# Sample recurrent states read twice: rounded copies for the read-out, fp32 states updated later, inside the MLP

**Profiler page.** How to read it: one execution, slowest core, us unless ns; L and a number is a source line. 1 busy time by engine, 2 the same in 40 slices (tenths; PEclk the granted TensorE clock), 3 DMA queues, 4 the chain that set the end, 5 groups by cost and what they waited for, 6 DMA issues and landing times.

```text
span 904.6 us, 17013 instructions; the slowest of 8 cores (895.4 to 904.6 us)
## 1 busy us (share of the span) xinstructions
PE 830.9 (92%) x6005; PEld 523.1 (58%) x6005; DVE 478.4 (53%) x902; ACT 370.5 (41%) x787; POOL 172.0 (19%) x229
## 2 busy tenths in 40 slices
PE   1588999999979899978799999999999999999996
PEld 1356687677666668745354565455446545654864
DVE  1365897587787877683352545244524533442422
ACT  3257874545757667531321433044213312311321
POOL 3110143343245542310001201100110021002001
PEclk9979999999998999989899999999999999999999
DMA  8999904957985731899985302210311012002101
GB/s 153 191 196 193 210 25 109 227 163 144 246 268 141 209 114 58 165 182 162 180 177 191 139 1 71 94 47 1 106 58 47 25 47 93 1 1 72 46 1 47
DMA packets 26864, 104.10 MB, mean 115 GB/s; under 512 B 3702, under 2 KB 4214, under 8 KB 22044
## 3 DMA queue, kind: packets, MB, share of 16 engines
q0 software_dynamic: 6336, 42.04, 27.6%
q1 hardware_dynamic: 18716, 54.93, 17.8%
q10 hardware_dynamic: 1728, 6.03, 2.0%
HBM read 119.47 MB, written 22.42 MB: 157 GB/s over the span
## 4 chain that ended last, share of the span: by engine, by line
PE 74%; DMA 11%; issue 5%; DVE 5%; ACT 3%; POOL 1%; DVEq 0%; SPq 0%; ACTq 0%; POOLq 0%
PE B L483 72%; DMA xn<-x 4%; DMA xe<-xp 3%; DMA ada<-w_ada 2%; ACT W L510 2%; PE B L494 1%; DVE W L527 1%; DMA gates<-xr 1%; DMA recs<-Sl 1%; DMA cB<-constB 1%; DVE hT L523 1%; DVE W L517 1%; DMA Sl<-srec 0%; DVE W L531 0%; DVE mix L517 0%
## 5 line engine op out<-in xcount | busy, mean ns | idle before, releaser
L483 PE MATMUL B<-h2T,wup 128*128 128x384 bf16 (+1 forms) x1536 | 240.2, 319 | 8.9 <-DVE uT L517 6.1
L483 PE MATMUL B<-wdn,uT 128*128 128x512 bf16 (+1 forms) x1120 | 237.5, 373 | 0.0
L510 ACT ACTIVATE W<-B 128x384 f32<-128x384 f32 (+2 forms) x241 | 118.8, 495 | 231.7 <-PE B L483 226.5
L483 PE MATMUL B<-hT,win 128*128 128x256 bf16 (+1 forms) x1728 | 202.2, 274 | 7.2 <-DMA win<-w_in 4.7
L483 PEld LDWEIGHTS B<-h2T,wup 128*128 128x128 bf16 x1536 | 151.0, 98 | 97.9 <-issue 13.0
L483 PEld LDWEIGHTS B<-hT,win 128*128 128x128 bf16 x1728 | 162.2, 100 | 33.0 <-issue 8.6
L483 PEld LDWEIGHTS B<-wdn,uT 128*128 128x128 bf16 x1120 | 109.0, 98 | 121.9
L517 DVE TENSOR_TENSOR uT<-W,B 128x384 bf16<-128x384 f32 (+1 forms) x192 | 100.7, 531 | 133.7 <-ACT W L510 112.8
L517 POOL TENSOR_TENSOR xr<-xr,W 128x512 f32<-128x512 f32 x63 | 82.3, 1307 | 434.1 <-DVE W L517 419.1
L517 DVE TENSOR_TENSOR W<-B,Gp 128x512 f32<-128x512 f32 (+1 forms) x65 | 43.9, 678 | 103.7 <-PE B L483 99.4
L483 PE MATMUL B<-wout,mix 128*128 128x512 bf16 x272 | 64.8, 389 | 7.6 <-DVE mix L517 6.9
(11 more groups left out here) (148 smaller groups left out, 642.1 us busy)
## 6 DMA issues: line engine op xcount, KB each, us to landing
x<-xr SPq DMA_DIRECT2D x17, 512.0 KB, 3.6
xn<-x SPq DMA_DIRECT2D x17, 512.0 KB, 4.1
xr<-x SPq DMA_DIRECT2D x17, 512.0 KB, 3.2
ada<-w_ada POOLq DMA_DIRECT2D x8, 1024.0 KB, 16.2
xr<-xp SPq DMA_DIRECT2D x16, 512.0 KB, 5.3
wdn<-w_down POOLq DMA_DIRECT2D x8, 1024.0 KB, 33.9
wup<-w_up POOLq DMA_DIRECT2D x8, 1024.0 KB, 22.8
yp<-xr SPq DMA_DIRECT2D x15, 512.0 KB, 2.6
```

The source lines that it names most:

```text
L483: ins = e.matmul(o_, lhsT=l_, rhs=r_, start=st, stop=sp_, skip_group_check=True)
L510: return P.op("act", lambda e: e.activation(out=out, in_=in_, func=func, **kw), r, w, c, prio=prio)
```

**Timings so far.**

| what | value |
|---|---|
| time, median of 3 runs | 905.68 us (905.5 to 921.36) |
| profiled execution, its own time | 906.19 us |
| its span on the slowest core | 904.6 us |
| PE busy | 830.9 us, 92% |
| DVE busy | 478.4 us, 53% |
| ACT busy | 370.5 us, 41% |
| POOL busy | 172.0 us, 19% |
| chain that ended last, share on PE | 74% |
| state loads (Sl<-srec), issued | 233.9 to 271.3 us |
| state stores (recs<-Sl), issued | 249.3 to 282.0 us |
| ACT rounding of a state, median | 618 ns x16 |
| DVE mask of the keys, median | 348 ns x16 |
| DVE update of a state, median | 683 ns x16 |
| POOL decay of a state, median | 1048 ns x16 |

**Reference program.**

```python
def hgrn2_chunked(q, k, logf, v, s0):
    ...
    upd = jnp.einsum("bnsHk,bnsHv->nbHkv", k_end, v)
    decay = jnp.exp(last[:, :, 0]).transpose(1, 0, 2, 3)
    def step(s, inp):
        d, u = inp
        return d[..., None] * s + u, s
    s_fin, s_prev = lax.scan(step, s0.astype(f32), (decay, upd))
    o_inter = jnp.einsum("bntHk,nbHkv->bntHv", q_dec, s_prev)
    o = (o_intra + o_inter).reshape(b, l, h, dv)
    return o, s_fin

def hybrid_layer(x, c, s_rec, ...):
    mod = jax.nn.silu(c) @ w_ada + b_ada
    h = rms_norm(x) * (1 + sc1) + sh1
    proj = h @ w_in            # q, f, i, g and three conv groups
    ...                        # hgrn2 (4 heads, state 128 x 128), short conv
    x = x + g1 * (jnp.concatenate([o_rec, o_conv], axis=-1) @ w_out)
    h2 = rms_norm(x) * (1 + sc2) + sh2
    x = x + g2 * (jnp.square(jax.nn.relu(h2 @ w_up)) @ w_down)
```

**Modification.** The states' input gets the layout 128 x 8192, so that one row holds all 16 states. Two cast DMAs on the GpSimd queue bring all states as bf16 into two tiles of 8 states, which take the place of the w_ada buffers; the read-out uses them directly. The blocks 10 and 11 of w_ada and the second gate are moved earlier for that. The sample tile writes the transposed keys and the values (bf16, 128 KB each) to DRAM. They are read back after the first MLP group, over regions that are free by then, and in the up projection of groups two to five every eighth column block is followed by the update of one state: load in fp32, mask, four matmuls, subtract, decay, store.

```diff
-    CAPS = {..., "X": (0, 8)}
+    CAPS = {..., "X": (0, 8), "Y": (0, 1)}
...
-    SlR = Ring("Sl", 7, [128, 512], F32, offset=u0)
-    kmR = Ring("km", 2, [128, 512], BF16, offset=SlR.end)
+    for q in range(2):
+        t, rg = place("St%d" % q, [128, 8, 512], BF16, offset=u0 + q * 8192)
...
+    SR = Ring("S", 2, [128, 512], F32, offset=xG + 4096)
...
+    def load_states():
+        for q in range(2):
+            dma("pool", flat(St[q]), srec_d[:, q * 4096:(q + 1) * 4096], [], [St_n[q]], MB2)
...
             else:
-                for ci in range(NCB):
-                    S, Sn = SlR.take()
-                    dma("sp", S[:], srec_d[ci], [], [Sn], 262144)
-                    Sb, sbn = SbR.take()
-                    copy("act", Sb[:], S[:], [Sn], [sbn])
-                    inter(ci, Sb, sbn)
-                    km, kmn = kmR.take()
-                    ts("dve", km[:], k_[:], cF[:, CR8 + ci:CR8 + ci + 1], None, ALU.mult, None, [kn, "cF"], [kmn], mode=1.0)
-                    U, Un = UR.take()
-                    mm([(U[:, hd * 128:(hd + 1) * 128], km[:, hd * 128:(hd + 1) * 128], v_[:, hd * 128:(hd + 1) * 128], True, True)
-                        for hd in range(4)], [kmn, vn], [Un])
-                    tt("dve", S[:], S[:], U[:, :], ALU.subtract, [Sn, Un], [Sn])
-                    tt("pool", v3(S), v3(S), bdec(dec, ci), ALU.mult, [Sn, dec_n], [Sn])
-                    dma("sp", recs_d[ci], S[:], [Sn], ["recs%d" % ci], 262144)
+                for q in range(2):
+                    for ci in range(8 * q, 8 * q + 8):
+                        inter(ci, St[q][:, ci % 8, :], St_n[q])
+                dma("sp", kv_d[0], k_[:], [kn], ["kvd0"], 131072)
+                dma("sp", kv_d[1], v_[:], [vn], ["kvd1"], 131072)
...
             tt("dve", uT[:, upos[fc], 0:N], W[:, 0:N], bank[:, 0:N], ALU.mult, [Wn, bn], ["uT%d" % fc])
+            if states and upos[fc] % 8 == 4:
+                state_step(states.pop(0))
+
+    def state_step(ci):
+        v3 = lambda t: t[:].rearrange("p (h v) -> p h v", v=128)
+        S, Sn = SR.take()
+        dma("sp", S[:], srec_d[:, ci * 512:(ci + 1) * 512], [], [Sn], 262144)
+        ts("dve", kmS[:], kS[:], cF[:, CR8 + ci:CR8 + ci + 1], None, ALU.mult, None, ["kS", "cF"], ["kmS", "modT0", "modT1"], mode=1.0)
+        U, Un = YB.take()
+        mm([(U[:, hd * 128:(hd + 1) * 128], kmS[:, hd * 128:(hd + 1) * 128], vS[:, hd * 128:(hd + 1) * 128], True, True)
+            for hd in range(4)], ["kmS", "vS"], [Un])
+        tt("dve", S[:], S[:], U[:, :], ALU.subtract, [Sn, Un], [Sn])
+        tt("pool", v3(S), v3(S), decS.t[0][:, :, ci:ci + 1].to_broadcast([128, 4, 128]), ALU.mult, [Sn, "decs0"], [Sn])
+        dma("sp", recs_d[ci], S[:], [Sn], ["recs%d" % ci], 262144)
...
+    def keep():
+        dma("sp", kS[:], kv_d[0], ["kvd0"], ["kS"], 131072)
+        dma("sp", vS[:], kv_d[1], ["kvd1"], ["vS"], 131072)
+        states.extend(range(16))
...
-            if n_ == 3 and step == "R":
+            if n_ == 3 and step == "G":
                 late_mod(1)
                 load_ada(10); load_ada(11)
-            if n_ == 4 and step == "Q":
+            if n_ == 3 and step == "B":
                 gates(1)
+                load_states()
...
     for n_, bl in enumerate(bgroups):
+        if n_ == 1:
+            keep()
         up(bl, *((h2T, "h2T") if n_ else (h2T0, "h2T0_")))
```

More of the change, by code:

```diff
@@ L51 @@
     BANKS = ["B%d" % i for i in range(8)]
-    CAPS = {"G": (2, 4), "M": (1, 2), "N": (0, 1), "U": (2, 3), "O": (1, 2), "D": (0, 1), "P": (0, 2), "X": (0, 8)}
+    CAPS = {"G": (2, 4), "M": (1, 2), "N": (0, 1), "U": (2, 3), "O": (1, 2), "D": (0, 1), "P": (0, 2), "X": (0, 8), "Y": (0, 1)}
     FIFO = "PXU"
@@ L461, in assemble @@
     xp_d = din("xp", [2048, 1024]); xs_d = din("xs", [128, 1024])
-    srec_d = din("srec", [16, 128, 512]); scv_d = din("sconvT", [128, 128]); vec_d = din("vecs", [128, 72])
+    srec_d = din("srec", [128, 8192]); scv_d = din("sconvT", [128, 128]); vec_d = din("vecs", [128, 72])
     cc_d = din("ccT", [128, 136]); bg_d = din("b_gate", [2048]); bg4_d = din("b_gate4", [4, 512])
@@ L470, in assemble @@
     gate_d = nc.dram_tensor("gates", [17, 2048], F32, kind="Internal").ap()
+    kv_d = nc.dram_tensor("kvs", [2, 128, 512], BF16, kind="Internal").ap()
     P = Prog(nc)
@@ L631, in assemble @@
     ucR = Ring("uc", 2, [128, 4, 2])
-    decR = Ring("dec", 3, [128, 4, 4]); decS = Ring("decs", 1, [128, 4, 16])
+    decR = Ring("dec", 3, [128, 4, 4])
     shl = one("shl", [128, 8, 2], BF16); cfe = one("cfe", [128, 8]); ecf = one("ecf", [128, 4])
@@ L651, in assemble @@
     nk2R = Ring("nx", 2, [128, 512], BF16, offset=8 * 8192 + 6144)
-    SlR = Ring("Sl", 7, [128, 512], F32, offset=u0)
-    kmR = Ring("km", 2, [128, 512], BF16, offset=SlR.end)
+    St, St_n = [], []
+    for q in range(2):
+        t, rg = place("St%d" % q, [128, 8, 512], BF16, offset=u0 + q * 8192)
+        P.buf("St%d" % q, rg); St.append(t); St_n.append("St%d" % q)
     wdn, wdn_n = [], []
@@ L684, in assemble @@
     gfin_b = one("gfin_b", [128, 1024])
+    md0 = at["p"]
     modT = one("modT", [128, 32, 17])
-    cF = one("cF", [128, NCF]); selb = one("selb", [128, 2], BF16); cB = one("cB", [128, NCB_], BF16)
+    kmS = one("kmS", [128, 512], BF16, offset=md0)
+    cF = one("cF", [128, NCF]); selb = one("selb", [128, 2], BF16); cb0 = at["p"]
+    cB = one("cB", [128, NCB_], BF16)
+    kS = one("kS", [128, 512], BF16, offset=cb0 + 2 * CS64); vS = one("vS", [128, 512], BF16, offset=cb0 + 2 * CS8)
     stR = Ring("st", 8, [128, 1])
+    decS = Ring("decs", 1, [128, 4, 16])
     assert at["p"] <= SBN
@@ L702, in take @@
             return PSB[plan[0][k] if plan else "B0"], n
-    GA, MR, NR, UR, OR, DR, PR, GB = (Banks(c) for c in "GMNUODPX")
+    GA, MR, NR, UR, OR, DR, PR, GB, YB = (Banks(c) for c in "GMNUODPXY")
     MB2 = 1024 * 512 * 4
@@ L1287, in down @@
                 final(s)
+    def keep():
+        dma("sp", kS[:], kv_d[0], ["kvd0"], ["kS"], 131072)
+        dma("sp", vS[:], kv_d[1], ["kvd1"], ["vS"], 131072)
+        states.extend(range(16))
     SAMPLE = 16
+    states = []
     tiles = [("p", 0), ("p", 1), ("p", 2), ("p", 3), ("s", 0), ("p", 4), ("p", 5), ("p", 6), ("p", 7)]
@@ L1432 @@
         m["xs"] = np.ascontiguousarray(x_sample[16 * c:16 * (c + 1)].reshape(128, 1024))
-        m["srec"] = np.ascontiguousarray(state_rec[0, 16 * c:16 * (c + 1)].transpose(0, 2, 1, 3).reshape(16, 128, 512))
+        m["srec"] = np.ascontiguousarray(state_rec[0, 16 * c:16 * (c + 1)].transpose(2, 0, 1, 3).reshape(128, 8192))
         m["sconvT"] = np.ascontiguousarray(state_conv[0, 16 * c:16 * (c + 1)].reshape(32, 4, 128).transpose(2, 1, 0).reshape(128, 128))
```

**Predicted.** The prediction took PE to bound the kernel nearly everywhere, the sample tile being one of few exceptions. Idle 4 plus clock 3 minus 2 for late states gave 5 us less, 905.7 - 5 = 901 us, between 894 and 908.

**Outcome.** Run time went down by 1.2%.

The kernel with the change takes 895.97 us (median of 5 runs), the kernel before 906.63 us in the same series. The ratio is 0.9884, with a 95% interval of 0.9868 to 0.9900: about 10.5 us less. In some runs of both kernels the cores of one die ran slower than the others; the ratios here leave those runs out.

The account below looks back on a forecast made before the run.

Parts of the forecast that it names:

- 4.95 us of idle PE from 250 to 280 us: Sample tile: PE idle, longest gap 2.08 us behind an ACT rounding of a state; about 4 us expected back.
- a clock of 0.69 in the last 10 us: Sample tile: the granted clock falls after the idle time, worth some 3.1 us, most of it expected back.
- The reason it gave: Sample tile: the read-out needs only two cast loads, as load, ACT rounding, mask, subtract and decay of each state leave.
- the idle term: Sample tile, 250 to 280 us: about 4 of the 4.95 us of PE idle time come back.
- its 3 us: Sample tile: gain from the granted clock no longer falling to 0.69, most of some 3.1 us.
- The wait for a w_ada block: A w_ada block landing late at 239.85 us costs 1.97 us; this may shrink or become a wait for the states.
- Zero net for the matmuls: Update matmuls, 0.22 us per state, 3.5 us for 16, leave the sample tile and come back whole in the MLP.
- The deduction of 2 us for late states: Read-out: 2 us off the gain, as the states' 4 MB follow w_ada on the same queue with high DMA share.
- the 16 us that were estimated for both: Cast loads of the states: 4 MB at 267 GB/s, landing before the read-out holds up the interleaved prompt work.
- 4 + 3 - 2: Whole kernel: idle time 4 us and clock 3 us gained, 2 us off for late states, 5 us less.

**Why the prediction was right on the whole, and where its sum fell short.**

The time fell, as forecast, and by more: the forecast was about 5 us less (901 us), the measurement 10.5 us less (895.97 us, ratio 0.9884, interval 0.9868 to 0.9900).

**The main cause.** The largest part of the gain comes from the update of the states leaving the sample tile, and with it the long way round of the fp32 state buffers. On the mean core (the mean of the eight cores' spans) that move alone made the kernel 4.9 us faster (901.3 to 896.4 us); without the 3.6 us that the update costs in the MLP it would be 8.5 us. Moving the w_ada blocks early as well brought this to 7.7 us, and the read-out from cast loads to some 12.5 us (888.8 us, timed in another series). So before its price the moved update is the largest part; net of it, the cast read-out's last 5 us weigh as much.

In the kernel before, seven buffers served 16 states, and each had to be loaded, rounded, read out, updated, decayed and stored before it took the next state: the seventh load was issued at 243.09 us, the eighth at 255.39 us, the last at 271.3 us, and the last rounding, on which the read-out waits, started at 279.3 us. With only the update moved into the MLP, the last load was issued at 255.9 us, the last rounding started at 264.0 us, and the mixer, counted here and below from the sample tile (about 214 us) to the first matmul of the MLP, took 183.4 us in place of 194.6 us. That is 11.2 of the 15.6 us which the full change takes off it. By the timed ratio the move alone gives less, 0.9960, about 3.6 of the 10.5 us: it pays the 3.6 us in the MLP, and its first MLP group is 3.2 us longer, which the full change does not have and no run explains.

With the decay and the store of each state kept in the tile, and the masks, matmuls and subtractions taken out, the mixer took 193.6 us, the kernel's ratio was 0.9988 (0.9966 to 1.0009), and PE's waits for roundings rose from 4.0 to 8.7 us, where the move of the whole update had brought them to 0.8 us. So the work on VectorE and TensorE was not what cost. It was something of what stayed in the tile: the decays on GpSimd, the traffic of the stores and the wait for the buffer. No run parts these three, nor the order that the list scheduler finds without them. For the buffer speak the waits of the SyncE queue before the change, 10.9 us for stores to land and 8.9 us for decays. Three buffers in place of seven, with the read-out freed from them, made the kernel 2.66% slower, with no engine busy for more than 59% of the time between 280 and 300 us.

The Trainium skill, Perfetto Trace Analysis, Optimization Strategy, says that repeated gaps on the engine that should be saturated can mean that there are too few buffers for the next tile. This case agrees: on core 3 PE's gaps behind the roundings (3.1 us in four waits) shrank to 1.1 us in three when the buffers were released earlier, and grew to 8.8 us in seven when only work was removed.

**Idle time and clock in the tile.** The prediction counted 4.95 us of idle PE from 250 to 280 us and a clock of 0.69 in the last 10 us, and took 4 and 3 us of gain from them. They came back: PE is busy 9.96, 10.00 and 10.00 of 10 us after, at a clock of 1.00. The reason it gave was only in part right. It saw that the read-out would need no roundings, and did not see why the roundings were late: with all 16 kept and only the update moved, PE waited 0.8 us for them in place of 4.0 us, and the loss of clock from 250 to 290 us, counted as time at full clock, fell from 2.6 to 0.2 us (means of the cores). The size of the idle term was short. It stopped at 280 us, while half of the gain came behind: as a mean of the cores idle time fell by 3.9 us up to 290 us and by 4.0 us from there to the MLP, 7.9 us in all. The clock came out near its 3 us: the loss over the mixer fell from 6.0 to 3.7 us.

**The wait for a w_ada block.** The prediction left open whether its 1.97 us would go. It did: after the change no core waits for one of these blocks. Moving these blocks and the gate earlier in the kernel before gave 0.9967 (0.9952 to 0.9981) by itself, some 3 us. Once the update had moved it gave only 0.3 us in the mixer, but 2.7 us on the whole mean core (4.9 to 7.7 us less). On the slowest core before, the wait was 2.0 us, but as a mean of the cores PE waited only 0.8 us for these blocks, so the rest of this gain is not the wait that the prediction named.

**Zero net for the matmuls.** The prediction took 3.5 us out of the tile and put 3.5 us into the MLP. The price in the MLP is right: from its first w_down matmul to its last it takes 438.5 us with the update in it and 434.9 us in five kernels without, 3.6 us. Nothing else is paid there: PE is busy 100.00 of 100 us from 500 to 600 us, where the DMA share is 0.28 with the states' loads and stores. The other side was too low. PE's busy time from the sample tile to the MLP fell by 9.1 us on core 3 (171.04 to 161.94), and by 7.7 us as a mean of the cores. The matmuls are 3.5 us of the mean, and the clock 2.4 us; for the remaining 1.9 us no run shows a cause. The prediction's sum had no term for them.

**The deduction of 2 us for late states.** This step failed. The two cast loads landed 13.1 and 14.1 us after their issue (236.5 and 243.9 us on the slowest core). From the first issue to the second landing that is 21.5 us, more than the 16 us that were estimated for both, yet in time: they had landed at 249.6 and 258.0 us, PE took up the two halves of the read-out at 254.9 and 262.5 us, and no core waited for them. With the update moved and the w_ada blocks early, the cast read-out is the only part left; its mixer is 4.1 us shorter than with the roundings (183.1 to 179.0) and the whole mean core 5.6 us (894.4 to 888.8, in different series), while the timed ratios (0.9903 and 0.9884) are not apart. So this term belonged on the side of the gain, and nothing had to come off for it.

The sum by parts is then: mixer 15.6 us less, first MLP group unchanged (49.6 and 49.5 us), the rest of the MLP 3.6 us more, 12 us less on the mean core, against 10.5 us by the timed runs, which go by the slowest core. Set against the forecast of 4 + 3 - 2: idle time 7.9 us, clock 2.4 us, other busy time 1.9 us, nothing off for late states. That the forecast lay within its range owes much to the range's width: its gain was half of the measured one.

**What to carry to other kernels.**

Follow the buffer, not only the engine: where a ring serves both a read that others wait for and a slow update with a store, the read can run at the pace of the store, and making the update cheaper may then do next to nothing (here 0.8 us for 16.5 us of VectorE work and 64 matmuls). Look in the DMA queue for the load that comes after as many loads as there are buffers, and for what stands before it. Compare several cores too: on the mean core the parts of this change stood clear of each other, which the slowest core's times did not show. Work that nobody waits for can go into a stretch where PE is full at its bare matmul price (0.22 us for a group of four here), if it brings its own buffers.

**What the hardware showed beyond that.**

The mask of the keys, a bf16 multiplication of 128 x 512 on VectorE, took 348 ns (median) in the sample tile and 959 ns in the MLP. The timelines of VectorE and of GpSimd on core 0 after the change show why (start, length):

```profile
471.55 0.34 DVE L522 TENSOR_SCALAR kmS<-kS,cF 128x512 bf16<-128x512 bf16 x1
500.24 0.49 DVE L522 TENSOR_SCALAR kmS<-kS,cF 128x512 bf16<-128x512 bf16 x1
507.11 0.96 DVE L522 TENSOR_SCALAR kmS<-kS,cF 128x512 bf16<-128x512 bf16 x1
517.73 0.96 DVE L522 TENSOR_SCALAR kmS<-kS,cF 128x512 bf16<-128x512 bf16 x1
...
499.54 1.05 POOL L518 TENSOR_TENSOR S<-S,decs 128x512 f32<-128x512 f32 x1 [6.07 <-DVE S L518]
506.87 1.05 POOL L518 TENSOR_TENSOR S<-S,decs 128x512 f32<-128x512 f32 x1 [6.29 <-DVE S L518]
517.50 1.05 POOL L518 TENSOR_TENSOR S<-S,decs 128x512 f32<-128x512 f32 x1 [9.57 <-DVE S L518]
```

Each long mask ends 0.14 to 0.15 us after the GpSimd decay that it started under: the decay from 506.87 us ends at 507.92, the mask at 508.07; the one from 499.54 ends at 500.59, the mask at 500.73. With no GpSimd operation beside it, at 471.55 us, the mask takes 0.34 us. In the MLP the mask of the next state starts right behind the subtraction and so falls under the decay of the state before. It cost TensorE nothing here: PE is busy 100.00 of 100 us, and VectorE only 48.92. The Trainium skill, SBUF — State Buffer, Who interferes with whom, says that VectorE in a two-port mode and GpSimd take a shared pair of ports in turn, and that the second one blocks until the first has finished. These rows agree that the mask waits; that it ends 0.14 to 0.15 us behind the decay, sooner than the 0.34 us it takes alone, the page does not say.
